# Weight rows in another order in every expert block, and the fullest expert one place forward

## The chip, the cores and the metric

The kernel runs on one core of one Trainium2 chip. The metric is the device time of one execution in microseconds (us). The engines of the core: PE (TensorE, matrix products), DVE (VectorE), ACT (ScalarE), POOL (GpSimd), SP (SyncE, which issues most DMAs); 16 DMA engines move the data.

## The reference

One layer of a decoder for 536 tokens: a mixer stage (state-space model and short convolution), then a mixture of 32 experts of which each token takes four, then a last norm. The change lies in the experts alone:

```
logits = (x2 @ w_router + b_router).astype(jnp.float32)
top_v, top_i = lax.top_k(logits, TOP_K)
gates = jax.nn.softmax(top_v, axis=-1)
...
gu = xe @ w_gate_up[e] + b_gate_up[e]
gate, up = gu[:, :D_FF], gu[:, D_FF:]
gate = jnp.minimum(gate, SWIGLU_LIMIT)
up = jnp.clip(up, -SWIGLU_LIMIT, SWIGLU_LIMIT)
h = gate * jax.nn.sigmoid(SWIGLU_ALPHA * gate) * (up + 1.0)
return h @ w_down[e] + b_down[e]
```

Each expert has 8 MB of gate-up weights (1024 x 2048) and 4 MB of down weights (1024 x 1024) in float32. A token's sum is its four experts' rows by their gates.

## The kernel before

**Blocks.** After the mixer and the router (up to about 270 us) come 33 positions, one block each. The experts are ranked by their number of tokens, except that expert 0 is rank 0. A *wide* block holds up to 128 tokens of one expert, a *small* one up to 64, a *quarter* up to 32. `pos_rank` says which rank stands at which position: wide (0); seven pairs of small and wide (1 to 14, `EARLY`); eight pairs of wide and small (15 to 30, `LATE`); then rank 1, the fullest expert, in a wide block (31) and its tokens beyond 128 in a quarter (32, `MAIN`), which uses the weights that are already there. So 17 wide, 15 small and one quarter.

**A wide block** splits each weight into a high and a low part to get float32 exactness out of three fast products. It has 24 units. Units 0 to 15 are the gate-up product: 8 weight rows k of 128 x 2048, each in two halves; units 16 to 23 are the down product's 8 rows. For each unit ACT copies the weights rounded (`split`, L1958: w_hi), DVE subtracts (L2314: w_lo), PE makes six products (`products`, L2125). There are 6 slots for split units, so ACT runs at most 6 units ahead. The order is (j % 8, j // 8): half 0 of all eight rows, then half 1 of all (`at`); only the first block goes row by row, both halves in turn. When a half is summed, ACT and DVE make h of it (`gated`, L1977, and `swiglu`, L2332 and L2335), PE transposes it (`h_transposes`, L2115), ACT and DVE split it. The transposes of half 0 stand ahead of unit 12 (in the first block of unit 16), those of half 1 ahead of unit 18; at unit 20 come the next block's x transposes (L2108) and biases.

**A small block** multiplies float32 directly with the tokens' two 64-wide groups side by side (`small_gate_up`, L2181: 16 units, half 0 of rows 0 to 7, then half 1; `small_down`, L2192: 8 rows). At row 4 of the down part it does the x transposes and biases of the next block.

**Loads.** There is one buffer for gate-up (`ring_lo`) and one for down (`ring_hi`, the tile w_out), so the next expert's weights go where the present ones lie. SP issues 8 loads per expert: four of 2 MB (rows 2j and 2j+1, both halves) and four of 1 MB (down). Each waits until its rows are used: behind a wide block until DVE has split 10, 12, ..., 24 units (L1836), behind a small one until PE counts 1 to 8 in `s_used` (the semaphore m_par in the listings), raised after half 1 of rows 1, 3, 5, 7 and after down rows 1, 3, 5, 7. SP's DMAs run in one queue (q1) and move in the order of issue. Ahead of an expert's loads SP issues its bias rows.

**Tokens.** POOL gathers the next block's tokens (L1883) and adds the finished block's rows to the sums in memory (L1891, called scatter here), both in queue q0.

Of the kernel before, what the change touches and what calls it, by code (L numbers as in the profile page):

```python
# [25 lines left out]
KD = D // P  # L26
# [14 lines left out]
E = 32  # L41
# [8 lines left out]
EARLY, LATE = 7, 8  # L50
PAIRS = EARLY + LATE
MAIN = 2 * PAIRS + 2
NPOS = MAIN + 1
SMALL_RANK = PAIRS + 2
NOVER = TOK * TOPK // Q_SLOTS + 1
Q_TILES = TOK // Q_SLOTS + 1
UNITS = 24
LOADS = 8
# [1041 lines left out]
def router(nc, a, scratch, stack, sb, sem, bank, keep, mid, tb):  # L1100
# [126 lines left out]
    def _(pool):  # L1227
# [10 lines left out]
        late = pos_rank_i[:, 1 + 2 * EARLY:MAIN - 1].rearrange("p (i a) -> p a i", a=2)  # L1238
# [5 lines left out]
        g.iota(pos_rank_i[:, MAIN - 1:NPOS], pattern=[[0, 2]], base=1, channel_multiplier=0)  # L1244
# [488 lines left out]
def experts(nc, a, out, scratch, stack, sb, sem, bank, keep, mid, tb, landed):  # L1733
# [49 lines left out]
    def at(j, first):  # L1783

        return (j // 2, j % 2) if first else (j % KD, j // KD)

    def raw(j, first=False):

        if j < 16:
            k, half = at(j, first)  # L1790
            return gu[:, k, :, half, :]
        return ring_hi[:, j - 16, :].rearrange("p (u n) -> p u n", u=2)
# [29 lines left out]
    def _(sp):  # L1822
# [10 lines left out]
        def load_behind_wide(e, q, lq, small=False, first=False):  # L1833
# [11 lines left out]
        load_behind_wide(expert_at(sp, 1), 1, 0, True, first=True)  # L1845
# [8 lines left out]
        bias_rows_small(expert_at(sp, MAIN), MAIN)  # L1854
# [3 lines left out]
        overflow(sp, lambda b: load_behind_small(over_expert(sp, b), b + NPOS, b + PAIRS, True))  # L1858
# [17 lines left out]
    def _(pool):  # L1876
# [59 lines left out]
        gather(MAIN, 4)  # L1936
        added(MAIN - 2)
        scatter(MAIN - 1, 1)
        added(MAIN - 1)
        gather(NPOS, 4)  # L1940
        more = more_blocks(pool)
        scatter(MAIN, 0, 4)
        added(MAIN)
# [4 lines left out]
    def _(act):  # L1948
        def split(q, lq, j, first=False):

            k, half = at(j, first)
            if j >= 16 and j % 2 == 0:
                act.wait_ge(landed[j // 2 - 4], 16 * q + 16)
            elif j < 16 and half == 0 and k % 2 == 0:
                act.wait_ge(landed[k // 2], 16 * q + 16)
            if not first or j >= SLOTS:
                act.wait_ge(s["w_used"], UNITS * lq + (j + 1 - SLOTS))
            nc.scalar.activation(high(j), raw(j, first), ACT.Copy).then_inc(s["w_hi"], 1)  # L1958
# [14 lines left out]
        def gated(q, lq, half, used):  # L1973
            act.wait_ge(s["w_used"], UNITS * lq + used)
# [18 lines left out]
        def wide(q, side, lq, next_parts):  # L1993
            for j in range(SLOTS, UNITS):
                if j == 13:
                    gated(q, lq, 0, 8)
                elif j == 17:
                    take_h(q, 0)
                elif j == 20:
                    gated(q, lq, 1, 16)  # L2000
                elif j == 22:
                    take_h(q, 1)
                split(q, lq, j)
            wide_end(q, side, lq, next_parts)

        def wide_first():

            for j in range(1, UNITS):
                if j == 20:
                    gated(0, 0, 0, 15)  # L2010
                elif j == 21:
                    gated(0, 0, 1, 16)
                elif j == 22:
                    take_h(0, 0)
                elif j == 23:
                    take_h(0, 1)
                split(0, 0, j, first=True)
            wide_end(0, 0, 0, 2)

        def wide_end(q, side, lq, next_parts):  # L2020
# [12 lines left out]
        def small(q, side, sq, lq):  # L2033
# [9 lines left out]
            split(q + 1, lq, 0)  # L2043
            split(q + 1, lq, 1)
            take_x(q + 1)
            split(q + 1, lq, 2)
            split(q + 1, lq, 3)
            act.wait_ge(t["s_used"], t0["s_used"] + LOADS * sq + LOADS)
            take_y(q, side, [512])
            split(q + 1, lq, 4)  # L2050
            split(q + 1, lq, 5)

        def quarter(q, sq):
# [5 lines left out]
            take_y(q, 0, [256])  # L2059
            take_x_quarter(q + 1)  # L2060

        act.sem_inc(s["y_free"], 1)
        wide_first()
# [8 lines left out]
        wide(MAIN - 1, 1, PAIRS + 1, 4)  # L2072
        quarter(MAIN, PAIRS)
        overflow(act, lambda b: quarter(b + NPOS, b + PAIRS + 1))
# [21 lines left out]
    def _(pe):  # L2096
# [21 lines left out]
        def products(lq, j, first_block=False):  # L2118

            k, half = at(j, first_block)  # L2120
# [33 lines left out]
        def wide(q, lq, e_next, next_parts, first=False):  # L2154
            pe.wait_ge(s["x_lo"], lq + 1)
            for j in range(UNITS):
                if j == 6:
                    select(e_next, q + 1)
                if j == (16 if first else 12):
# [16 lines left out]
                products(lq, j, first)  # L2176
# [27 lines left out]
        def quarter(q, sq, loads, e_next):  # L2204

            pe.wait_ge(t["x_s"], t0["x_s"] + sq + 1)
            for k in range(KD):
# [9 lines left out]
                if k == 3:  # L2217
# [16 lines left out]
            x_transposes(q + 1, 4)  # L2234

        def small(q, sq, e_next):

            pe.wait_ge(t["x_s"], t0["x_s"] + sq + 1)
            for k in range(KD):
                if k % 2 == 0:  # L2240
                    pe.wait_ge(landed[k // 2], 16 * q + 16)
                small_gate_up(sq, 0, k)
                if k == 2:
                    select(e_next, q + 1)
            for k in range(KD):
                if k == 3:
                    pe.wait_ge(s["y_free"], q + 1)
                    small_h_transposes(q, 0)
                small_gate_up(sq, 1, k)
            pe.wait_ge(s["h_hi"], 2 * q + 1)  # L2250
            for k in range(KD):
                if k % 2 == 0:
                    pe.wait_ge(landed[4 + k // 2], 16 * q + 16)
# [4 lines left out]
                if k == 4:  # L2258
# [3 lines left out]
                small_down(k)  # L2262

        def over(b):
            set_bias_quarter(b + NPOS)
            quarter(b + NPOS, b + PAIRS + 1, b + NPOS, over_expert(pe, b + 1))

        wide(0, 0, expert_at(pe, 1), 2, first=True)
        with pe.Fori(0, EARLY - 1) as i:
            small(2 * i + 1, i, expert_at(pe, 2 * i + 2))  # L2270
# [220 lines left out]
```

## Time and profile before

| | |
|---|---|
| median of 3 runs | 1361.11 us (1359.87 to 1364.28) |
| profiled execution, its own time | 1362.96 us |
| its span, first to last instruction | 1361.2 us |
| mean granted TensorE clock | 0.975 of full |
| PE busy | 1252.1 us, 92% |
| DVE busy | 830.2 us, 61% |
| ACT busy | 604.5 us, 44% |
| weights and other data by q1 | 435.28 MB, 78.5% of 16 engines' span |
| by q0 | 21.30 MB, 6.7% |

Busy time is the sum of an engine's instructions; a busy PE isn't PE at its peak, since matmuls overlap. The DMA share is the mean busy share of the 16 DMA engines, and it can read a little over 1 in a short window. All times in the views are counted from the span's start.

### The profile page before, as it was taken

The page shows a single profiled execution, that of the slowest core. Times are in us where ns is not written, and L with a number is a line of the kernel's source. Part 1 is how long each engine was busy: PE and PEld are TensorE (multiplying, and loading weights), DVE is VectorE, ACT ScalarE, POOL GpSimd, SP SyncE. Part 2 cuts the span into 40 slices and gives each one's busy share as a digit, 9 for nine tenths or more (in the row PEclk, how much of TensorE's full clock was granted, in tenths as well). Part 3 has the DMA queues.
Part 4 walks back from the last instruction along what each step waited for, and adds up shares of the span by engine and source line. Part 5 has one row for each costly group of instructions (what it writes and reads, how often), then busy time and mean ns, then how long its engine had stood idle before and what let it go on. Part 6 is the DMA issues. An engine that isn't in the chain of part 4 may idle for free.

```text
span 1361.2 us, 19018 instructions
## 1 busy us (share of the span) xinstructions
PE 1252.1 (92%) x6184; PEld 804.1 (59%) x6185; DVE 830.2 (61%) x1352; ACT 604.5 (44%) x826; POOL 140.9 (10%) x157
## 2 busy tenths in 40 slices
PE   7999999889898989989898999989898989998992
PEld 5888854464646464646465865565656464746461
DVE  3896668682828273746465956474738383837373
ACT  4011342472626363544445845362636262636352
POOL 8100020010010101001010000000000001010100
PEclk9999999889999999999999999999999999999996
DMA  9610276498999999999999999999999999999924
GB/s 320 86 36 1 80 258 254 154 344 324 416 408 419 406 417 399 421 398 417 396 393 404 400 383 417 391 415 389 411 396 417 386 418 392 421 388 423 395 95 145
DMA packets 67331, 457.12 MB, mean 336 GB/s; under 512 B 15917, under 2 KB 19509, under 8 KB 34521
## 3 DMA queue, kind: packets, MB, share of 16 engines
q1 hardware_dynamic: 56344, 435.28, 78.5%
q0 software_dynamic: 10944, 21.30, 6.7%
q8 instruction: 24, 0.39, 0.1%
q14 instruction: 19, 0.15, 0.0%
HBM read 440.26 MB, written 23.50 MB: 341 GB/s over the span
## 4 chain that ended last, share of the span: by engine, by line
PE 41%; DMA 21%; DVE 11%; issue 4%; ACT 2%; DVEq 0%; SPq 0%; ACTq 0%; POOLq 0%
PE bank L2125 21%; DMA ring_lo<-in_w_gate_up 20%; PE bank L2181 16%; DVE w_lo L2314 7%; PE bank L2115 1%; ACT w_hi L1958 1%; DVE cmix L2335 1%; DVE cmix L2332 1%; PE bank L2108 1%; PE bank L2211 1%; PE bank L2201 0%; ACT cmix L1977 0%; PE bank L2229 0%; PE bank L2150 0%; DMA x<-token_sums 0%
## 5 line engine op out<-in xcount | busy, mean ns | idle before, releaser
L2314 DVE TENSOR_TENSOR w_lo<-ring_lo,w_hi 128x1024 fp32r<-128x1024 f32 x271 | 316.1, 1219 | 140.7 <-ACT w_hi L1958 140.7
L1958 ACT ACTIVATE w_hi<-ring_lo 128x1024 fp32r<-128x1024 f32 x271 | 268.1, 1049 | 122.9 <-DMA ring_lo<-in_w_gate_up 110.2
L2125 PE MATMUL bank<-w_hi,x_hi 128*128 128x512 f32 x544 | 179.4, 412 | 50.2 <-DVE w_lo L2314 47.7
L2181 PE MATMUL bank<-ring_lo,x_s 128*64 128x512 f32 x960 | 215.9, 597 | 0.0
L2125 PE MATMUL bank<-w_lo,x_hi 128*128 128x512 f32 x544 | 172.6, 399 | 0.0
L2125 PE MATMUL bank<-w_hi,x_lo 128*128 128x512 f32 x544 | 171.4, 397 | 0.0
L2314 DVE TENSOR_TENSOR w_lo<-w_out,w_hi 128x1024 fp32r<-128x1024 f32 x136 | 160.1, 1216 | 2.6 <-ACT w_hi L1958 2.4
L2125 PEld LDWEIGHTS bank<-w_hi,x_hi 128*128 128x128 f32 x544 | 100.3, 194 | 88.2 <-DVE w_lo L2314 55.4
L1958 ACT ACTIVATE w_hi<-w_out 128x1024 fp32r<-128x1024 f32 x136 | 138.4, 1054 | 11.3 <-PE bank L2125 11.3
L2181 PEld LDWEIGHTS bank<-ring_lo,x_s 128*64 128x64 f32 x960 | 64.9, 137 | 118.8 <-issue 116.6
L1891 POOL DMA_INDIRECT token_sums<-ymix,row_cur x33 | 52.4, 1588 | 735.8 <-ACT ymix L1988 735.8
L2125 PEld LDWEIGHTS bank<-w_lo,x_hi 128*128 128x128 f32 x544 | 105.0, 193 | 23.3
L2125 PEld LDWEIGHTS bank<-w_hi,x_lo 128*128 128x128 f32 x544 | 104.6, 192 | 23.3
L2340 DVE TENSOR_SCALAR cmix<-bank 128x256 f32<-128x256 f32 x30 | 12.7, 424 | 165.3 <-ACT cmix L2040 165.3
L2192 PE MATMUL bank<-w_out,h_s 128*64 128x512 f32 x480 | 112.2, 598 | 0.0
L2125 PE MATMUL bank<-w_hi,h_hi 128*128 128x512 f32 x272 | 88.3, 406 | 2.1 <-DVE h_lo L2327 2.1
L2125 PE MATMUL bank<-w_lo,h_hi 128*128 128x512 f32 x272 | 84.7, 393 | 0.0
L2125 PE MATMUL bank<-w_hi,h_lo 128*128 128x512 f32 x272 | 84.3, 391 | 0.0
L2040 ACT ACTIVATE cmix<-bank 128x256 f32<-128x256 f32 x30 | 11.5, 384 | 151.8 <-PE bank L2181 151.8
L1988 ACT ACTIVATE ymix<-bank,gate_cur 128x512 f32<-128x512 f32 (+1 forms) x50 | 32.0, 675 | 93.3 <-PE bank L2125 87.8
L2294 DVE TENSOR_REDUCE sel<-bank 128x2 f32<-128x6 f32 x33 | 5.4, 164 | 107.6 <-PE bank L2101 105.7
L553 PE MATMUL bank<-hT,ring_lo 128*128 128x272 f32 x224 | 69.6, 392 | 0.0
(443 smaller groups left out, 1409.7 us busy)
## 6 DMA issues: line engine op xcount, KB each, us to landing
ring_lo<-in_w_gate_up SPq DMA_DIRECT2D x128, 2048.0 KB, 12.9
w_out<-in_w_down SPq DMA_DIRECT2D x128, 1024.0 KB, 17.3
ring_lo<-in_w_in SPq DMA_DIRECT2D x3, 2048.0 KB, 21.1
w_out<-in_w_out SPq DMA_DIRECT2D x2, 2048.0 KB, 8.9
x<-in_x_prompt SPq DMA_DIRECT2D x6, 512.0 KB, 11.8
bias<-bias_rows SPq DMA_DIRECT2D x132, 3.0 KB
ring_lo<-in_w_in SPq DMA_DIRECT2D x2, 1024.0 KB, 11.1
token_sums<-x SPq DMA_DIRECT2D x4, 512.0 KB
```

The source lines that it names most:

```text
L553: last = nc.tensor.matmul(hi[:, 0:REST], w_k(ORDER[n], k), hT[:, k, HALF:TOK], start=(k == 0), stop=(k == KD - 1))
L1891: nc.gpsimd.indirect_dma_start(row_parts["acc", parts], bass.IndirectOffsetOnAxis(ap=row_cur[:, side:side + 1].bitcast(U32), axis=0), yo[: ...
L1958: nc.scalar.activation(high(j), raw(j, first), ACT.Copy).then_inc(s["w_hi"], 1)
L1988: last = nc.scalar.activation(yo[:, h * 512:h * 512 + n], bank[4 + h][:, 0:n], ACT.Copy, scale=gate_cur[:, side:side + 1])
L2108: last = nc.tensor.transpose(bank[6 + k // 4][:, (k % 4) * P:(k % 4 + 1) * P], xg[:, k * P:(k + 1) * P], ident[:])
L2115: last = nc.tensor.transpose(bank[6 + half][:, k * P:(k + 1) * P], h_sb[:, c:c + 2 * P - 1:2], ident[:])
L2125: last = nc.tensor.matmul(bank[b + u][:], v[:, k, :], part(j)[:, u, :], start=(j == 16 and first), stop=(k == KD - 1 and part is high and ...
L2181: last = nc.tensor.matmul(bank[2 * half][64 * u:64 * u + 64, :], x_s[:, k % 4, 64 * (k // 4):64 * (k // 4) + 64], gu[:, k, :, half, 256 * ...
L2192: last = nc.tensor.matmul(bank[4][64 * u:64 * u + 64, :], h_s[:, 2 * half + c, 64 * u0:64 * u0 + 64], ring_hi[:, k, 512 * u:512 * u + 512] ...
L2211: last = nc.tensor.matmul(bank[0][32 * c:32 * c + 32, :], x_s[:, k % 2, 32 * (k // 2):32 * (k // 2) + 32], gu[:, k, :, c // 2, 256 * (c % ...
L2314: v.tensor_tensor(low(j), raw(j, first), high(j).bitcast(F32), ALU.subtract).then_inc(s["w_lo"], 1)
L2332: v.tensor_scalar(u_sb, bank[2 * half + 1][:], LIMIT + 1.0, 1.0 - LIMIT, ALU.min, ALU.max).then_inc(s["clip"], 1)
```

## The change

`SWEEP` sets one order for all gate-up products: rows 0 to 3 with both halves in turn (units 0 to 7), then half 0 of rows 4 to 7, then half 1 of rows 4 to 7. Wide blocks, small blocks and the first block use it. With it, the points at which SP may load move: behind a wide block after 4, 8, 14, 16, 18, 20, 22 and 24 units; behind a small one `s_used` still counts from half 1 of the odd rows, which now comes after units 4, 8, 14 and 16. Half 0 of a wide block is summed after unit 12 instead of 8, so ACT's and DVE's work on it moves from ahead of split 13 to ahead of split 17, and its transposes from unit 12 to 14. The first block's own version goes.

The places: `LATE` is 7; position 29 is a wide block of rank 16 (`EXTRA`), 30 the fullest expert's wide block (`TOP`), 31 its quarter (`REST_OF_TOP`), 32 a small block with the expert of fewest tokens (`FINAL`). There are still 17 wide, 15 small and one quarter.

```diff
-EARLY, LATE = 7, 8
+EARLY, LATE = 7, 7
...
+SWEEP = [(k, half) for k in range(4) for half in range(2)] + [(k, half) for half in range(2) for k in range(4, 8)]
...
-                sp.wait_ge(s["w_lo"], UNITS * lq + (4 + 4 * j if first and j < 4 else 10 + 2 * j))
+                sp.wait_ge(s["w_lo"], UNITS * lq + (4, 8, 14, 16, 18, 20, 22, 24)[j])
...
-        bias_rows_small(expert_at(sp, MAIN), MAIN)
+        load_behind_wide(expert_at(sp, TOP), TOP, PAIRS + 1)
+        bias_rows_small(expert_at(sp, REST_OF_TOP), REST_OF_TOP)
+        load_behind_small(expert_at(sp, FINAL), FINAL, PAIRS, True)
         sp.wait_ge(keep["bd_added"], 16 * NT)
...
             for j in range(SLOTS, UNITS):
-                if j == 13:
-                    gated(q, lq, 0, 8)
-                elif j == 17:
+                if j == 17:
+                    gated(q, lq, 0)
+                elif j == 20:
                     take_h(q, 0)
-                elif j == 20:
-                    gated(q, lq, 1, 16)
-                elif j == 22:
+                elif j == 21:
+                    gated(q, lq, 1)
+                elif j == 23:
                     take_h(q, 1)
...
-                if j == (16 if first else 12):
+                if j == 14:
                     h_transposes(q, 0)
...
-            for k in range(KD):
-                if k % 2 == 0:
-                    pe.wait_ge(landed[k // 2], 16 * q + 16)
-                small_gate_up(sq, 0, k)
...
+            for k, half in SWEEP:
+                if half == 0 and k % 2 == 0:
+                    pe.wait_ge(landed[k // 2], 16 * loads)
+                if half == 1 and k == 7:
                     pe.wait_ge(s["y_free"], q + 1)
                     small_h_transposes(q, 0)
-                small_gate_up(sq, 1, k)
+                small_gate_up(sq, half, k)
...
-        wide(MAIN - 1, PAIRS + 1, expert_at(pe, MAIN), 4)
-        quarter(MAIN, PAIRS, MAIN, over_expert(pe, 0))
+        wide(EXTRA, PAIRS + 1, expert_at(pe, TOP), 1)
+        wide(TOP, PAIRS + 2, expert_at(pe, REST_OF_TOP), 4)
+        quarter(REST_OF_TOP, PAIRS, REST_OF_TOP, expert_at(pe, FINAL), 2)
+        small(FINAL, PAIRS + 1, FINAL, over_expert(pe, 0), 4)
```

PE in a small block, gate-up part, before. landed0 to landed3 are the four 2 MB loads; two products make a unit; the rows of L2101, left out, choose the next block's tokens, and L2201 transposes h of half 0:

```order
L2181 MATMUL bank<-ring_lo,x_s 64x512 [waits landed0]
L2181 MATMUL bank<-ring_lo,x_s 64x512 x3
L2181 MATMUL bank<-ring_lo,x_s 64x512 [waits landed1]
...
L2181 MATMUL bank<-ring_lo,x_s 64x512 [waits landed2]
...
L2181 MATMUL bank<-ring_lo,x_s 64x512 [waits landed3]
L2181 MATMUL bank<-ring_lo,x_s 64x512 x9
...
L2201 MATMUL bank<-ident,cmix 128x128 [waits e_h]
L2201 MATMUL bank<-ident,cmix 128x128
L2181 MATMUL bank<-ring_lo,x_s 64x512 x10
```

The same place now:

```order
L2182 MATMUL bank<-ring_lo,x_s 64x512 [waits landed0]
L2182 MATMUL bank<-ring_lo,x_s 64x512 x5
...
L2182 MATMUL bank<-ring_lo,x_s 64x512 [waits landed1]
L2182 MATMUL bank<-ring_lo,x_s 64x512 x7
L2182 MATMUL bank<-ring_lo,x_s 64x512 [waits landed2]
...
L2182 MATMUL bank<-ring_lo,x_s 64x512 [waits landed3]
L2182 MATMUL bank<-ring_lo,x_s 64x512 x9
...
L2202 MATMUL bank<-ident,cmix 128x128 [waits e_h]
L2202 MATMUL bank<-ident,cmix 128x128
L2182 MATMUL bank<-ring_lo,x_s 64x512 x2
```

Four units now hang on each of the first two loads instead of two, and both halves of their rows are done before the third load is asked for; the transposes stand ahead of the last unit instead of five units before the end.

SP at the end of the program, before: behind the last expert's loads come the quarter's bias rows and the final norm's weights.

```order
L1080 ISA [waits m_par]
L1080 DMA w_out<-in_w_down 128x2048
...
L1090 ISA [waits e_bias_used]
L1090 DMA bias<-bias_rows 3x2x256
...
L1856 DMA x<-in_norm_final 128x1024 [waits bd_added]
```

The same place now, from the last load of `TOP` (which waits on e_w_lo, so on a wide block):

```order
L1082 ISA [waits e_w_lo]
L1082 DMA w_out<-in_w_down 128x2048
...
L1092 ISA [waits e_bias_used]
L1092 DMA bias<-bias_rows 3x2x256
...
L1082 ISA [waits m_par]
L1082 DMA ring_lo<-in_w_gate_up 128x4096
...
L1082 DMA w_out<-in_w_down 128x2048
L1858 DMA x<-in_norm_final 128x1024 [waits bd_added]
```

A whole expert's loads, which wait on m_par (`s_used`, here counted by the quarter), now stand behind the last wide block and ahead of the final norm's weights.

## Rows read from the trace of the kernel before

**Rows 1.** The page: PE over the span; DMA busy tenths in 40 slices.

```profile
PE 1252.1 (92%) x6184; PEld 804.1 (59%) x6185; DVE 830.2 (61%) x1352; ACT 604.5 (44%) x826; POOL 140.9 (10%) x157
...
DMA  9610276498999999999999999999999999999924
```

**Rows 2.** Windows: length, busy us by engine, TensorE's clock, DMA share, GB/s.

```profile
444.92:509.47 64.55, 60.02 (x285) 36.55 (x286) 37.08 (x47) 30.54 (x38) 5.40 (x4) 1.00 1.01 412
704.63:804.96 100.33, 96.61 (x453) 66.75 (x455) 70.97 (x84) 59.47 (x70) 8.42 (x6) 0.98 1.00 403
```

**Rows 3.** Chain that ended last, 640 to 740 us: start, length, what.

```profile
654.25 19.07 DMA ring_lo<-in_w_gate_up
...
685.58 5.50 PE bank L2125 x24
...
704.63 2.73 PE bank L2181 x12
...
719.64 19.02 DMA ring_lo<-in_w_gate_up
```

**Rows 4.** Timeline, small block to wide block: start, length, engine, instructions [idle before].

```profile
713.91 6.07 SPq L1080 DMA_DIRECT2D ring_lo<-in_w_gate_up  x4
...
723.79 2.00 ACT L1958 ACTIVATE w_hi<-ring_lo 128x1024 fp32r<-128x1024 f32 x2 [0.89 <-DMA ring_lo<-in_w_gate_up]
...
728.49 0.74 PE L2125 MATMUL bank<-w_hi,x_hi 128*128 128x512 f32 x2
...
738.68 6.74 ACT L1958 ACTIVATE w_hi<-ring_lo 128x1024 fp32r<-128x1024 f32 x7 [3.10 <-DMA ring_lo<-in_w_gate_up]
...
741.05 0.74 PE L2125 MATMUL bank<-w_hi,x_hi 128*128 128x512 f32 x2 [1.97 <-DVE w_lo L2314]
```

**Rows 5.** Windows around the starts of small blocks; 460 to 472 between them.

```profile
451.00:457.00 6.00, 6.00 (x30) 1.95 (x26) 0.85 (x2) 0.77 (x2) 0.00 (x0) 1.00 1.02 318
460.00:472.00 12.00, 12.00 (x61) 5.87 (x58) 6.76 (x8) 6.13 (x9) 0.34 (x1) 1.00 1.01 433
777.00:783.00 6.00, 6.00 (x32) 4.83 (x31) 5.81 (x11) 4.88 (x6) 1.19 (x1) 1.00 0.93 307
810.00:818.00 8.00, 8.00 (x40) 2.76 (x38) 0.85 (x2) 0.77 (x2) 0.27 (x1) 1.00 0.82 247
1006.00:1012.00 6.00, 6.00 (x30) 2.07 (x28) 0.85 (x2) 0.77 (x2) 0.00 (x0) 1.00 0.80 248
```

**Rows 6.** Timeline: first product of the second of two wide blocks.

```profile
769.88 0.61 PE L2125 MATMUL bank<-w_hi,x_hi 128*128 128x512 f32 x2
```

**Rows 7.** DMA queues, 451 to 457 us: packets, MB, share of 16 engines.

```profile
q0 software_dynamic: 270, 0.89, 57.9%
```

**Rows 8.** Timeline of PE in the first block, and the first small one.

```profile
299.20 0.74 PE L2115 MATMUL bank<-ident,cmix 128*128 128x128 f32 x4 [1.02 <-DVE cmix L2335]
...
302.05 1.22 PE L2125 MATMUL bank<-w_hi,h_hi 128*128 128x512 f32 x2 [2.10 <-DVE h_lo L2327]
...
316.15 2.80 PE L2181 MATMUL bank<-ring_lo,x_s 128*64 128x512 f32 x12
```

**Rows 9.** DMA issues, 310.0 to 310.2, then 325.4 to 325.6: us to landing.

```profile
w_out<-in_w_down SPq DMA_DIRECT2D x1, 1024.0 KB, 9.7
...
ring_lo<-in_w_gate_up SPq DMA_DIRECT2D x1, 2048.0 KB, 8.7
```

**Rows 10.** DMA issues, 1202.7 to 1202.9 us: the first load for position 29.

```profile
ring_lo<-in_w_gate_up SPq DMA_DIRECT2D x1, 2048.0 KB, 8.5
```

**Rows 11.** Timeline of the quarter: gate-up, down, and the next x.

```profile
1321.52 3.64 PE L2211 MATMUL bank<-ring_lo,x_s 128*32 128x512 f32 x32
...
1331.60 5.35 PE L2229 MATMUL bank<-w_out,h_s 128*32 128x256 f32 x64 [0.53 <-ACT h_s L2057]
...
1337.61 0.38 ACT L1971 ACTIVATE x_s<-bank 128x256 f32<-128x256 f32 x1
```

More of the change, by code:

```diff
@@ L1935, in _ @@
             scatter(2 * i + (2 * EARLY + 2), 0, 2)
[L1936 to L1939, printed above, removed]
+        gather(TOP)
+        added(EXTRA - 1)
+        scatter(EXTRA, 1)
+        gather(REST_OF_TOP, 4)
+        added(EXTRA)
+        scatter(TOP, 0)
+        gather(FINAL, 2)
+        added(TOP)
+        scatter(REST_OF_TOP, 1, 4)
+        added(REST_OF_TOP)
         gather(NPOS, 4)
         more = more_blocks(pool)
-        scatter(MAIN, 0, 4)
-        added(MAIN)
+        scatter(FINAL, 0, 2)
+        added(FINAL)
         overflow(pool, over, more)
@@ L2058, in quarter @@
             act.wait_ge(t["s_used"], t0["s_used"] + LOADS * sq + LOADS)
-            take_y(q, 0, [256])
-            take_x_quarter(q + 1)
+            take_y(q, side, [256])
+            if next_parts == 2:
+                take_x_small(q + 1)
+            else:
+                take_x_quarter(q + 1)
         act.sem_inc(s["y_free"], 1)
-        wide_first()
+        for j in range(1, SLOTS):
+            split(0, 0, j, first=True)
+        wide(0, 0, 0, 2)
         with act.Fori(0, EARLY - 1) as i:
@@ L2071, in _ @@
             small(2 * i + (2 * EARLY + 2), 0, i + EARLY, i + (EARLY + 2))
-        wide(MAIN - 1, 1, PAIRS + 1, 4)
-        quarter(MAIN, PAIRS)
-        overflow(act, lambda b: quarter(b + NPOS, b + PAIRS + 1))
+        wide(EXTRA, 1, PAIRS + 1, 1)
+        wide(TOP, 0, PAIRS + 2, 4)
+        quarter(REST_OF_TOP, 1, PAIRS, 2)
+        small(FINAL, 0, PAIRS + 1)
+        overflow(act, lambda b: quarter(b + NPOS, 0, b + (PAIRS + 2), 4))
         def square(q):
@@ L2152, in set_bias_small, with wide @@
             last.then_inc(s["bias_used"], 1)
-        def wide(q, lq, e_next, next_parts, first=False):
+        def wide(q, lq, e_next, next_parts):
             pe.wait_ge(s["x_lo"], lq + 1)
@@ L2175, in wide @@
                         set_bias_quarter(q + 1)
-                products(lq, j, first)
+                products(lq, j)
         def small_gate_up(sq, half, k):
@@ L2202, in small_h_transposes, with quarter @@
             last.then_inc(s["hT_psum"], 1)
-        def quarter(q, sq, loads, e_next):
+        def quarter(q, sq, loads, e_next, next_parts):
             pe.wait_ge(t["x_s"], t0["x_s"] + sq + 1)
@@ L2252, in small @@
                 if k % 2 == 0:
-                    pe.wait_ge(landed[4 + k // 2], 16 * q + 16)
+                    pe.wait_ge(landed[4 + k // 2], 16 * loads)
                 if k == 3:
@@ L2353, in next_slots, with wide @@
                 part_row(sq, parts)
[L2355 to L2370 removed]
+        def wide(q, side, lq, e_next, base, next_parts, next_sq=None, blocks_back=2):
             pick(e_next, base, next_parts)
@@ L2417, in _ @@
         for j in range(1, SLOTS):
-            split(0, j, first=True)
-        wide_first(expert_at(dve, 1))
+            split(0, j)
+        wide(0, 0, 0, expert_at(dve, 1), zero[:, 0:1], 2, 0, blocks_back=0)
         with dve.Fori(0, EARLY - 1) as i:
```

163 lines of the change are left out of this document (76 added, 87 removed).

## The prediction

> **What bounds the kernel now.** I read the page first: the DMA line of the 40 slices stands at 9 (90% or more) all through the expert stage, and only the last two slices fall off [rows 1]. So I asked for the windows between the starts of small blocks, one pair (small, then wide) each. A pair takes 64.55 us and the stretch with two wide blocks in a row 100.33; PE is busy for 60.02 and 96.61 of it, DMA's share is 1.01 and 1.00 [rows 2]. PE and DMA are both nearly full, so the question is which waits for which, and the chain answers: in each pair it goes from the fourth weight load of a wide block (19 us of DMA) through that block's products and the small block's gate-up to that small block's own issue of the next loads [rows 3]. Each expert's weights lie in one buffer, so a load waits until the block before has used its slot, and a wide block waits for its loads.
>
> The hand-over of one pair shows how. The small block starts at 704.63. The four 2 MB loads of the next wide block are issued after its units 10, 12, 14 and 16 of 16, the first at 713.91, 9.3 us in [rows 3, 4]. The fourth, after the last unit, starts at about 719.6: a unit costs (719.6 - 704.6) / 16 = 0.94 us. ScalarE's waits for the loads end at 723.79 and, three loads later, 738.68: 4.96 us per 2 MB [rows 4]. The wide block's first product comes at 728.49, so a small block holds PE for 23.9 us. A wide unit takes 5.50 / 4 = 1.375 us [rows 3], and each load feeds only two units, as the first half goes through all eight weight rows first. So PE waits at every load, last until 741.05, 2.4 us behind the landing [rows 4].
>
> While a small block runs and the next loads aren't issued yet, the weight stream runs dry. Saturated, it moves 433 GB/s at a share of 1.01; in the lull of an early pair 318 GB/s, of a late pair 248, in the two-wide stretch 307 and 247 [rows 5].
>
> **What the change does, and the sum.** The chain is made of loads, so I follow the first load's landing (L0) of each wide block.
>
> (1) Earlier release. In a wide block the first two loads are released after units 4 and 8 instead of 10 and 12, in a small one too; the rest as before. The first load behind a small block is issued 4 x 0.94 = 3.8 us after its start instead of 9.3. In a steady pair, with L0 at T: PE starts at T+2.4; a load now feeds four units (5.5 us) and lands each 4.96, so PE keeps going. Units 10 and 11 need the fourth load, T + 14.9 + 2.4 = 17.3, where PE would be at 2.4 + 10 x 1.375 = 16.2: about 1 us of wait. A wide block whose weights are there takes from 769.88 to the small block at 804.96, 35.1 us [rows 2, 6]. So the small block starts at T+38.4 and issues at T+42.2, while the stream, with the rest of the first expert (24.8 us at 4.96 per 2 MB) and the second (12 MB, 29.8 us), is busy up to T+54.6 at the least. It never runs dry; the wide block ends behind the stream instead of the stream behind the small block.
>
> What a filled lull is worth I bound from both sides. By bytes: length x (1 - rate / 433), that is 1.6 us in an early pair, 2.6 in a late one, 1.7 and 3.4 in the two-wide stretch [rows 5]. By busy share against 1.01: 0, 1.2, 0.5 and 1.5 us. The difference is the gathers and scatters (queue q0), which in the early lull hold the engines for 57.9% of 6 us [rows 7]: beside weights they either cost that again or slip in between. I see no row that decides, and take the middle: 0.8, 1.9, 1.1 and 2.5. Between L0 of the first wide block behind a small one (position 2) and L0 of position 29 lie six early lulls, the two of the two-wide stretch and six late ones: 6 x 0.8 + 1.1 + 2.5 + 6 x 1.9 = 19.8 us; by bytes 30, by share 9.5.
>
> The Trainium skill speaks to this choice: "Perfetto Trace Analysis", section Identifying the Most-Contended Engine, says to judge DMA by how much of HBM's rate is used and not by occupancy, since 16 engines make occupancy misleading. The early lull agrees, with a share of 1.02 at 318 GB/s beside 1.01 at 433 [rows 5]. By that rule the term is 30 us and the whole 10 us better than my sum; by occupancy it is 9.5 and 10 us worse.
>
> (2) The first block. Its order had both halves end together, so the transposes and the products behind them waited for h, 1.02 and 2.10 us, and the small block began at 316.15 [rows 8]. Now the 16 gate-up units end at about 299.2 as before, and eight units (11.0), the block's transposes and biases (estimate 1.8, from 0.5 to 0.9 each) follow without these waits: 312.0. Its loads come from a full stream, the last landing at about 310.1 + 9.7 = 319.8; before, the next load was issued at 325.5 and landed 8.7 later, at 334.2 [rows 9]. Now it is issued at 315.8, before the stream ends, and lands at 319.8 + 4.96 + 0 to 3.5 us for the gather and scatter (57.9% of 6 [rows 7]), say 1.8: 326.6. Gain 7.5. PE is then late for some two pairs (59.0 a pair against 63.7), which costs the stream nothing, since releases stay ahead of it.
>
> (3) The end. L0 of position 29 was 1202.8 + 8.5 = 1211.3 [rows 10]; now 1211.3 - 7.5 - 19.8 = 1184.0. Before, wide 29, small 30, wide 31 and the quarter followed, the last matmul ending at 1331.60 + 5.35 = 1336.95 [rows 11]: 125.6 us behind. Now two wides, the quarter and a small: 2.4 + 1.0 + 35.1 to 1222.5, 35.1 to 1257.6, the quarter and the taking of the next x 1337.99 - 1321.52 = 16.5 to 1274.1, the small block 23.9 less about 1.4 (estimate) for the next block's transposes and biases, which it no longer has: 1296.6, 112.6 us behind. Gain 13.0. The swap alone adds a wait: the last expert's loads now stand behind the quarter's slots. The first goes at 1257.6 + 1.8, the fourth only after the second weight pair of the quarter's down part, 1331.60 + 1.34 - 1321.52 = 11.4 us in, 1269.0 [rows 11]. With 2 us from issue to data (estimate: 8.5 less the 4.96 of the transfer, and some of it is gathers) and a free stream, the 12 MB land by about 1259.4 + 2 + 29.8 = 1291, with the scatters 1293; the last is needed at 1294. So it just hides; each microsecond later is paid in full.
>
> (4) Behind the last matmul came 1361.2 - 1336.95 = 24.3 us of eviction, scatter and final norm; the last y is twice as wide, 0.2 more (estimate). The final norm's weights are loaded behind the last expert, some 10 us before their use.
>
> Sum: 7.5 + 19.8 + 13.0 - 0.2 = 40 us, a span of 1321. The profiled execution (1362.96) lies 1.9 above the median of the runs, so against the median, 1361.1 - 40 = **1321 us**.
>
> **Rivals.** *The lulls only move.* If a gather or scatter beside weights costs the stream all that the lull cost, term (1) is nought and the start and the end remain: 1321 + 20 = 1341, with losses in part 1331 to 1346. For it: the early share of 1.01 [rows 2]. Against: the late lulls, where the share falls to 0.80 [rows 5]. *Better than bytes*: gathers slip in wholly and the first pairs gain more: 1300 to 1310. *PE waits for h, slower than before.* The transposes of the first half now stand two units (2.75 us) behind the half's last product instead of four, and a wait there holds all products behind it, on PE and so the slots and loads. The nearest row is the first block, where the place was that of use: 3.1 us in all [rows 8]. A steady pair hides 63.7 + 2.4 - 62.3 = 3.8 us (a small block ends at T + 62.3). It turns slower only where a wide block loses 3.8 + 40 / 15 = 6.5 us or more; at 8 us, 1321 + 15 x 4.2 = 1384. *Nothing happens:* SyncE's loads stand in one queue, and one late wait ahead of the first (the bias rows') holds all; then 1361.
>
> **How the numbers follow.** Forecast with its two bounds (1311 to 1331): 0.70; lulls only move: 0.15; better than bytes: 0.07; nothing: 0.04; slower: 0.04. The range 1308 to 1340 leaves out most of the third, half of the second and the last two, some 2 in 10. About 0.3% is what a measurement of this kernel tells from no change. Faster by more: 0.93, within it: 0.03, slower: 0.04.
>
> **What will show it.** Right: L0 waits of ScalarE in a wide block shrink to one short wait; pairs of 63 to 64 us; DMA at 400 to 420 GB/s without dips at a small block's start; the first small block at 312; the last matmul some 113 us behind L0 of position 29, and no wait of the last small block for weights. Wrong: pairs still at 64.5 with a full share (lulls moved), PE waits on DVE ahead of the transposes of several us a block, or the last small block waiting for its down weights.

## The result, and the profile after

The changed kernel takes 1354.38 us (median; 1353.96 to 1356.17) against 1361.95 of the kernel before in the same comparison: a ratio of 0.9947, 95% interval 0.9927 to 0.9966. It is faster, but by 7.6 us where 40 were forecast; 1354 lies outside the range of 1308 to 1340. The span fell from 1361.2 to 1352.4 us, by 8.8.

The page after, to be laid beside [rows 1]: PE, and DMA busy tenths. DMA stands at 9 as before, and all that the new end did was to move the two emptier slices.

```profile
PE 1251.8 (93%) x6184; PEld 808.7 (60%) x6185; DVE 828.7 (61%) x1352; ACT 609.2 (45%) x826; POOL 145.9 (11%) x159
...
DMA  9610176399999999999999999999999999999194
```

Windows from one small block's start to the next, columns as in [rows 2]: two early pairs, the two-wide stretch, a late pair. They last about as long as the 64.55 and 100.33 of [rows 2], or longer, where the sum had pairs of 63 to 64. Of the twelve pairs up to position 28 the first two, in which PE makes up for being late, take 60.5 and 62.7 us, the one behind the two-wide stretch 63.3, and the other nine 64.4 to 65.9.

```profile
436.06:501.95 65.89, 60.93 (x284) 37.80 (x286) 37.07 (x47) 30.52 (x38) 5.89 (x4) 0.97 1.01 415
631.94:696.84 64.90, 60.82 (x285) 37.83 (x286) 37.00 (x47) 30.52 (x38) 5.88 (x4) 0.97 1.00 411
696.84:797.70 100.86, 96.53 (x453) 66.71 (x455) 71.19 (x84) 59.52 (x70) 8.65 (x6) 0.98 1.00 405
...
1055.02:1119.48 64.46, 61.19 (x285) 37.72 (x286) 36.92 (x47) 31.36 (x38) 5.88 (x4) 0.97 0.99 406
```

The start of it went as foretold. Timeline of PE in the first block, to [rows 8]: the waits of 1.02 and 2.10 us are 0 and 0.49, and the first small block starts at 312.75.

```profile
300.12 0.73 PE L2126 MATMUL bank<-w_hi,h_hi 128*128 128x512 f32 x2 [0.49 <-DVE h_lo L2333]
...
312.75 2.80 PE L2182 MATMUL bank<-ring_lo,x_s 128*64 128x512 f32 x12
```

The first loads for position 2 and for position 29: their issue on SP, and from the list of DMA issues the us to landing, as in [rows 9, 10].

```profile
316.95 3.79 SPq L1082 DMA_DIRECT2D ring_lo<-in_w_gate_up  x2
...
1188.56 11.22 SPq L1082 DMA_DIRECT2D ring_lo<-in_w_gate_up  x4
...
ring_lo<-in_w_gate_up SPq DMA_DIRECT2D x1, 2048.0 KB, 10.1
...
ring_lo<-in_w_gate_up SPq DMA_DIRECT2D x1, 2048.0 KB, 15.7
```

They land at 316.95 + 10.1 = 327.05 and 1188.56 + 15.7 = 1204.3; before at 325.5 + 8.7 = 334.2 and 1202.8 + 8.5 = 1211.3 [rows 9, 10]. Both are some 7 us earlier. The landings of the first load of a wide block, worked out from the trace the same way all along:

```
position        2       8      14      21      29
before      334.2   528.0   723.8   953.4  1211.4
after       327.0   522.6   717.6   946.8  1204.3
gain          7.2     5.5     6.2     6.6     7.1
```

So the first block's 7.2 us stay, and the twelve pairs and the two-wide stretch behind it add nothing. This was the place where 19.8 us were expected.

**Where the engines part.** The trace holds 16 rises of the semaphore of each load. I take them as the arrivals of its parts on the 16 DMA engines; the trace doesn't number the engines. "Landed" in the lists above is the last of the 16. The us from the first to the last arrival, for the first load of a wide block, tell what the mean share hides (e2 to e10 are the experiments below):

```
position                       2     6    10    14    21    27
before                       2.0   2.0   2.5   2.9   2.5   1.5
after                        2.9   7.5   8.6   9.5  10.2   9.5
e3 before, rows dealt out    1.8   2.0   1.6   1.0   0.6   0.4
e2 after, rows dealt out     2.4   2.8   5.4   6.6   5.0   6.6
e9 dealt out by eights       2.6   4.6   9.5   9.9   9.6   9.6
e5 after, late release       2.7   4.0   4.5   4.6   4.5   4.0
e10 = e2, short bias rows    2.2   3.6   4.6   4.7   4.5   6.3
e4 after, no token rows      2.4   0.4   0.4   0.6   0.4   0.3
```

After the change some engines run ahead of others, at first further in each pair, until they are some 10 us ahead, which is two whole loads at 4.96 us each. A wide block starts on a load only when all 16 parts are there. In a late pair one sees the engines that are ahead run dry at the small block's start, while the first load, issued at 1059.15, lands 16.6 us later. Windows of 3 us after, columns as above: from 1058 the engines are busy for 0.73 on average, from 1061 they are full again.

```profile
1055.02:1058.02 3.00, 3.00 (x20) 1.02 (x21) 0.02 (x1) 1.26 (x2) 0.70 (x1) 1.00 0.84 350
1058.02:1061.02 3.00, 3.00 (x16) 1.00 (x18) 0.36 (x2) 0.00 (x0) 1.92 (x2) 1.00 0.73 209
1061.02:1064.02 3.00, 3.00 (x18) 1.00 (x16) 0.00 (x0) 0.00 (x0) 0.00 (x0) 1.00 1.03 363
...
1082.02:1085.02 3.00, 3.00 (x9) 2.39 (x8) 3.00 (x4) 2.57 (x4) 2.07 (x1) 0.53 1.00 423
```

My theory (S) from this: a pair lasts as long as its fullest DMA engine has work, lull or not; the engines differ by the token rows. A block with n tokens has them in partitions 0 to n - 1, so the engines that serve these partitions move all rows. The lull was the time in which the other engines waited for them. Rivals: A, all engines are equally full and token rows just cost what they cost; B, PE's waits for h, which did grow, set the pair. PE's waits, us in total, times, longest, first two of before, then the three longest of the expert stage after. The wait for split weights (w_lo) is gone, the wait for h (cmix) has grown, and those for x (x_lo, and the gathered rows in ymix) have come:

```profile
PE bank L2125 <- DVE w_lo L2314: 47.7, 30, 2.1
PE bank L2115 <- DVE cmix L2335: 15.5, 23, 1.0
...
PE bank L2116 <- DVE cmix L2341: 25.0, 14, 2.6
PE bank L2126 <- DVE x_lo L2326: 15.2, 11, 2.5
PE bank L2109 <- DMA ymix<-ffn_in,idx_next: 9.8, 8, 3.5
```

### The profile page after: what moved, and what is told of

The parts are those of the page before. It is cut to its first block, busy times and chain, and to the rows that moved or that the text cites. A ratio compares the mean times of both kernels' runs of the same rounds, so it can differ in the third digit from the quotient of the medians.

```text
span 1352.4 us, 18891 instructions
## 1 busy us (share of the span) xinstructions
PE 1251.8 (93%) x6184; PEld 808.7 (60%) x6185; DVE 828.7 (61%) x1352; ACT 609.2 (45%) x826; POOL 145.9 (11%) x159
## 4 chain that ended last, share of the span: by engine, by line
PE 42%; DMA 21%; DVE 9%; issue 4%; ACT 4%; DVEq 0%; SPq 0%; ACTq 0%; POOL 0%; POOLq 0%
PE bank L2126 24%; DMA ring_lo<-in_w_gate_up 19%; PE bank L2182 14%; DVE w_lo L2320 6%; ACT w_hi L1965 3%; PE bank L2116 1%; DMA ymix<-ffn_in,idx_next 1%; PE bank L2193 1%; DVE cmix L2338 1%; PE bank L2109 1%; DVE cmix L2341 1%; ACT cmix L1984 0%; DVE h_lo L2333 0%; PE bank L2202 0%; DMA x<-token_sums 0%
## 5 line engine op out<-in xcount | busy, mean ns | idle before, releaser
L1893 POOL DMA_INDIRECT token_sums<-ymix,row_cur x33 | 57.5, 1744 | 763.8 <-ACT ymix L1995 763.8
L2126 PEld LDWEIGHTS bank<-w_hi,x_hi 128*128 128x128 f32 x544 | 103.4, 198 | 49.2 <-issue 25.7
```

The costliest lines, as they stand in the source:

```text
L1893: nc.gpsimd.indirect_dma_start(row_parts["acc", parts], bass.IndirectOffsetOnAxis(ap=row_cur[:, side:side + 1].bitcast(U32), axis=0), yo[: ...
L2126: last = nc.tensor.matmul(bank[b + u][:], v[:, k, :], part(j)[:, u, :], start=(j == 16 and first), stop=(k == KD - 1 and part is high and ...
```

## The experiments

**e1, the order alone.** The row order and release points of the change with the old positions: `LATE = 8`, `MAIN` and the old end.

> The new row order and the new release points alone; positions and end as before the change. My prediction's sum gives 1361 - 7.5 - 19.8 = 1334 us for it. Theory now (the filled lulls give nothing, only the first block's hand-over does): 1361 less the 9.1 us by which the second last small block starts earlier in the changed kernel (1184.43 against 1193.55), so 1352, 1349 to 1355. If the change of the end were what eats the gain, this kernel would be clearly faster than the changed one (1354), by 5 us or more.

Measured: 1352.49 us, ratio 0.9932 (0.9911 to 0.9952). So all of the gain lies in the order and its release points. The new end is 1.9 us worse than the old one or, as the intervals overlap, the same; it didn't eat a gain. Two of its pairs, 65.0 and 65.2 us (a third takes 63.3):

```profile
500.12:565.12 65.00, 61.04 (x283) 37.59 (x282) 36.99 (x47) 31.45 (x38) 5.89 (x4) 0.97 1.01 413
...
924.81:989.99 65.18, 60.87 (x283) 37.77 (x282) 37.10 (x47) 30.54 (x38) 5.89 (x4) 0.97 0.98 402
```

**e2 and e3, token rows dealt out.** The table that says which rank of a block's tokens goes to which partition is permuted, so that 16 consecutive ranks fall on 16 different engines, by either of two ideas of which partitions an engine serves (`by_four` is the table cut into runs of four partitions); e2 on the changed kernel, e3 on the one before.

```diff
+        for q in range(2):
+            for v in range(2):
+                g.iota(by_four[0][:, q, v], pattern=[[8, 2], [1, 4], [32, 4]], base=4 * q + 16 * (v ^ q), channel_multiplier=0)
+                g.iota(by_four[1][:, q, v], pattern=[[0, 2], [1, 4], [16, 4]], base=4 * q + 8 * (v ^ q), channel_multiplier=0)
...
```

> The changed kernel, but a block's tokens are not put into partitions 0, 1, 2, ... in order; they are dealt out over all 16 groups of partitions, so that each DMA engine moves about the same number of token rows whatever the block's fill. Theory S (the stream goes at the pace of its fullest DMA engine; token rows lie on some engines alone): the spread of the 16 arrivals of one load, which grew from 1.3 to about 10 us in the changed kernel, stays under 4 us, a pair takes 62.5 to 64 us instead of 65, the whole 1325 to 1345. Rival A (all engines are equally full, token rows cost what they cost): no change, 1351 to 1357. Rival B (PE waits for h behind the moved transposes, and that sets the pair): no change either, 1351 to 1357.

> The kernel before the change, with the same dealing out of tokens over the partitions. Theory S: here the lull at the start of a small block lets the fullest engine catch up in each pair, so the arrivals of a load lie 2 to 3 us apart anyway; the fullest engine still sets when the stream is through, so each pair gains some of what e2 gains, 0.5 to 1.5 us: 1340 to 1355. Rival A: 1359 to 1364. If S holds, e2 must gain more against its own base than e3 does, since only there nothing else than the fullest engine sets the pair.

Measured: e2 1333.31 us, ratio 0.9790 (0.9771 to 0.9809); e3 1342.94, ratio 0.9869 (0.9850 to 0.9887). The same bytes in the same DMAs, 21 us less in e2, and 18.5 us less in e3 than in the kernel before. Both times lie in their ranges, but the arrivals in e2 don't: up to 6.6 us apart in the table, where I had expected under 4 (e10 looks into that). Pairs of e2, an early and two late ones:

```profile
434.39:499.00 64.61, 60.80 (x283) 37.81 (x283) 37.01 (x47) 30.56 (x38) 5.88 (x4) 0.97 1.01 415
1038.91:1102.37 63.46, 60.97 (x283) 37.79 (x282) 37.10 (x47) 30.66 (x38) 5.87 (x4) 0.97 1.01 419
976.80:1038.91 62.11, 59.55 (x283) 36.54 (x282) 37.02 (x47) 30.91 (x38) 5.50 (x4) 1.00 1.01 419
```

A and B are out: the transposes stand where they stood, and the late pairs lost 2.2 us on average (64.5 to 62.3) by rows alone. Two pairs of e3:

```profile
444.01:508.65 64.64, 59.98 (x284) 36.55 (x283) 37.10 (x47) 30.54 (x38) 5.41 (x4) 1.00 1.01 412
1051.72:1114.54 62.82, 59.68 (x284) 36.62 (x283) 37.01 (x47) 30.54 (x38) 5.39 (x4) 1.00 1.01 413
```

A rival that I hadn't listed is that PE waits for the gathered rows themselves, and that these come sooner when they are dealt out. PE's waits for a gather between 312 and 1200 us, first in the changed kernel, then in e2, fell by 3.4 us of the 21, and the kernel before has none, yet e3 gains its 18.5:

```profile
PE bank L2109 <- DMA ymix<-ffn_in,idx_next: 6.3, 7, 1.4
...
PE bank L2116 <- DMA ymix<-ffn_in,idx_next: 2.9, 4, 1.4
```

e3 also shows whose time the late lull was. It issues its loads as late as the kernel before, but in the 6 us that [rows 5] has at a share of 0.80 and 248 GB/s (from 6.3 us behind a small block's start) its engines are full:

```profile
994.90:1000.90 6.00, 6.00 (x30) 2.07 (x28) 0.85 (x2) 0.77 (x2) 0.00 (x0) 1.00 1.01 330
```

In both kernels the early pairs gain less (63.2 to 64.6 us from the third pair to the sixth), with a share of 1.01: there the mean itself is full. So even with evened engines the filled lull gives little: from the first small block to the last but one of the same position (28) e2 takes 852.5 us and e3 861.9, and of these 9.4 the first two pairs alone give 6.1 (60.5 and 62.0 against 64.2 and 64.4). Counted by loads, from position 2 to position 29, it is 857.8 against 860.7 us.

**e9, which partitions one engine serves.** As e2, but rank r goes to partition 8 (r mod 16) + r / 16.

```diff
+        g.iota(tb["iota_s"][:].bitcast(I32).rearrange("p (g i) -> p g i", i=8), pattern=[[1, 16], [16, 8]], base=0, channel_multiplier=0)
...
```

> As e2, but the tokens are dealt over the 16 runs of 8 neighbouring partitions only: a block with 64 tokens or fewer in a wide block fills partitions 0 to 3 of each run first, in a small block with 32 or fewer the same in each half. This asks which partitions one DMA engine serves. Trainium skill, DMA: Bandwidth & Descriptors, section The descriptor swizzle: engine = 8 x (partition / 64) + (partition / 4) mod 8, so that an engine serves two runs of four, 32 partitions apart; by that, the even engines carry most rows here, and the kernel is about as slow as the changed one: 1348 to 1357, with the arrivals of a load 8 to 11 us apart. If an engine serves 8 neighbouring partitions, it is as even as e2: 1329 to 1337, arrivals 3 to 8 us apart.

Measured: 1356.01 us, ratio 0.9967 (0.9953 to 0.9981), arrivals nearly 10 us apart, both as the rule had it. All that e2 gained is lost again. An even spread over partitions isn't one over engines, and the rule of the Trainium skill that is given there (DMA: Bandwidth & Descriptors, The descriptor swizzle) is borne out. Its pairs, 65.01 four times in a row early on, one of the four at a clock of 1.00, the others at 0.97:

```profile
500.03:565.04 65.01, 59.62 (x284) 36.54 (x283) 37.00 (x47) 30.66 (x38) 5.88 (x4) 1.00 1.01 416
1054.41:1119.31 64.90, 60.90 (x284) 37.76 (x283) 37.31 (x47) 30.72 (x38) 5.66 (x4) 0.97 0.98 402
```

**The price worked out.** Packets of the trace, time on one engine: 16 KB of weights 611 ns; a 4 KB row 159 ns when gathered and 327 ns when scatter-added; a 2 KB half row 85 and 176 ns. A pair's weights are 25.17 MB / 16 / 16 KB = 96 packets an engine, 58.7 us. An engine with eight rows of a wide block adds 8 x 0.486 = 3.9, with eight half rows of a small one 8 x 0.261 = 2.1: 64.7 us for the fullest engine (estimate), against 64.0 to 65.2 measured in the late pairs of both kernels but for one of 63.3. The mean engine has less. Queues in the pair from 1055.02 after: packets, MB, share of 16 engines.

```profile
q1 hardware_dynamic: 2377, 25.31, 93.2%
q0 software_dynamic: 512, 0.85, 5.7%
```

5.7% of 64.46 is 3.7 us; with the weights' 58.7 that makes 62.4 (estimate), against 62.3 on average in e2. The prices are those of the common packet: q1's share of 93.2% is 60.1 us, so some packets took longer, and these sums are good to a microsecond or two.

**e4 and e6, without rows.** The bound on the row numbers of scatter-adds and gathers (e4), or scatter-adds alone (e6), is set to 0, so that all rows but row 0 are skipped; for a scatter-add:

```diff
-                                         yo[:, 0:D // parts], None, bounds_check=parts * TOK - 1, oob_is_err=False,
+                                         yo[:, 0:D // parts], None, bounds_check=0, oob_is_err=False,
```

> The changed kernel with the token rows of the gathers and scatter-adds of the expert stage left out (the DMAs are issued, but all rows but row 0 are skipped), so its result is not the layer's. Theory S and rival A: the weights alone take 25.17 MB / 433 GB/s = 58.1 us a pair, PE is busy for some 60, so a pair falls from 65 to 60 to 61.5 and the whole to 1295 to 1310. Rival B (PE waits for h): pairs stay at 64 to 65, the whole within 10 us of 1354.

> The changed kernel with the scatter-adds' rows left out (issued, but all rows but row 0 are skipped), the gathers kept; its result is not the layer's. In the trace a 4 KB row of a gather holds a DMA engine for 159 ns and a 4 KB row of a scatter-add for 327 ns. If the engines' time is what a pair pays, the scatter-adds are two thirds of what e4 took away (59 us): 1354 - 40 = 1314, 1306 to 1320. If rows cost by their bytes, half: 1325, 1320 to 1330.

Measured: e4 1295.06 us (ratio 0.9516, 0.9488 to 0.9544), e6 1301.86 (0.9551, 0.9536 to 0.9567). Two pairs of e4, then two of e6:

```profile
433.02:493.56 60.54, 59.55 (x283) 36.55 (x282) 37.02 (x47) 31.51 (x38) 5.46 (x4) 1.00 1.00 417
1013.41:1073.92 60.51, 59.49 (x284) 36.55 (x283) 36.92 (x47) 31.51 (x38) 5.45 (x4) 1.00 1.00 416
```

```profile
433.67:494.19 60.52, 59.53 (x284) 36.55 (x283) 37.00 (x47) 31.44 (x38) 5.40 (x4) 1.00 1.01 424
1017.04:1078.32 61.28, 59.52 (x283) 36.54 (x282) 37.01 (x47) 31.15 (x38) 5.38 (x4) 1.00 1.01 421
```

60.5 us is what PE needs for a pair in the new order, with the waits for h that are left there (13.7 us from 312 to 1200, against 27.0 in the changed kernel): B is out a second time. e6 missed its expectation, 1306 to 1320: I had split the 59 us of e4 by the rows' times, but they end at PE's 60.5, and with the gathers alone the fullest engine needs about that much (58.7 + 8 x 0.159 + 8 x 0.085 = 60.6, an estimate); prices under a floor don't add up.

**e5, the early release undone.** The loads wait as before the change, the order stays.

```diff
-                sp.wait_ge(s["w_lo"], UNITS * lq + (4, 8, 14, 16, 18, 20, 22, 24)[j])
+                sp.wait_ge(s["w_lo"], UNITS * lq + 10 + 2 * j)
...
-            if half == 1 and k % 2 == 1:
+            if SWEEP.index((k, half)) in (9, 12, 13, 15):
```

> The changed kernel with its row order, first block and end, but the first two loads are released as late as before the change (10 and 12 units in a wide block, 10 and 13 in a small one), so the lull at a small block's start is back. Theory S (a pair lasts as long as its fullest DMA engine has work, lull or not): steady pairs of 64.5 to 65.3 us as in both kernels, arrivals of one load 2 to 4 us apart instead of 10, and of the first block's gain only the earlier end of the block is left: first load for position 2 at 312.8 + 9.3 + 8.5 = 330.6 instead of 327.0 (before: 334.3), so 3.6 us slower than the changed kernel: 1358, 1355 to 1361. By my prediction's own term for the lulls it would be 19.8 us slower than a kernel with early release.

Measured: 1360.03 us, ratio 0.9982 (0.9972 to 0.9991). Steady pairs as in the changed kernel, with the lull:

```profile
507.92:573.00 65.08, 60.84 (x284) 37.76 (x283) 37.18 (x47) 30.54 (x38) 5.88 (x4) 0.97 1.01 411
1061.56:1126.27 64.71, 60.84 (x283) 37.86 (x283) 37.01 (x47) 30.55 (x38) 5.88 (x4) 0.97 0.98 403
```

So early release is worth some 5 us in all (3.6 expected), and at the start alone: the first load for position 2 lands at 333.2 us (330.6 expected), 6.2 behind the changed kernel, and that for position 29 at 1210.6, 6.3 behind. The arrivals lie mostly 4 to 6 us apart, more than the 2 to 4 expected; the pause in issuing evens them only in part here.

**e7 and e8, the end.** e7 is e2 with the old positions and end; e8 is e2 with one wait more:

```diff
             for j in range(LOADS):
+                if rows_first and j == 1:
+                    sp.wait_ge(s["x_in"], 16 * q + 16)
...
```

> e2's dealing out of tokens and the new row order, with the positions and the end of the kernel before the change. e1 against the changed kernel says that the old end is 1.9 us better: 1333.3 - 1.9 = 1331, and with the 3 us that the dealing out saved between the last small block and the end in e3 (100.8 against 103.6) 1328: 1326 to 1333. If the new end is worth its 13 us once the engines are even: 1340 or more.

> e2 with one wait more: of the last expert's loads all but the first are held back until the gather of its tokens has landed. Theory: that gather took 14.9 us because it shares the DMA engines with 12 MB of weights, and the last small block waits for it. Beside one 2 MB load it should land 5 to 7 us after its issue; then the weights set the end (10 MB behind the gather at 4.96 us per 2 MB), and the last matmul comes 5 to 7 us earlier: 1327, 1325 to 1331. If the gather is slow by itself, the loads just start later: 1338 or more.

Measured: e7 1330.38 us, ratio 0.9760 (0.9739 to 0.9780), the fastest kernel here that computes the layer, and faster than the kernels before and after by 24 us or more; e8 1333.11, ratio 0.9787 (0.9770 to 0.9805), no gain over e2, where 1325 to 1331 was expected. A late pair of e7:

```profile
1102.43:1164.44 62.01, 59.52 (x284) 36.56 (x283) 37.01 (x47) 30.92 (x38) 5.54 (x4) 1.00 1.01 416
```

In e8 the gather landed after 8.6 us (5 to 7 expected) instead of 14.9 and the small block began 15.0 us after the quarter instead of 20.9 in e2, but then it stood for its weights, 5.9 us in all. From the list of issues and the chain of e8:

```profile
ymix<-ffn_in,idx_next POOLq DMA_INDIRECT x1, 8.6
...
1276.55 16.63 DMA ring_lo<-in_w_gate_up
1293.22 4.51 PE bank L2191 x20
```

So the gather's wait and the weights' trade against each other: 12 MB and the rows have to move between the quarter's start and the last small block's end, in whatever order.

**e10, what is left.** e2 with two columns of each bias row instead of 512.

```diff
-    return eng.dma_start(tb["bias"][32 * c:32 * c + 3, :], scratch["bias"][e, c])
+    return eng.dma_start(tb["bias"][32 * c:32 * c + 3, 0:2], scratch["bias"][e, c][:, 0:2])
...
```

> As e2, but each bias load brings two columns of its three rows instead of 512, so the biases of all experts but the first are wrong. In e2 the arrivals of a load still drift apart by some 0.7 us a pair. The bias rows, eight loads of three rows a pair, can go over three engines only. If they are what is left on the fullest engine, the drift falls under 0.4 us a pair and the kernel gains 3 to 8 us: 1326 to 1331. If the drift has another cause: 1331 to 1335 and the same drift.

Measured: 1329.65 us, ratio 0.9780 (0.9762 to 0.9797), whose interval overlaps e2's: not settled. The early drift went (3.6 us at position 6, 4.7 at 14, against 2.8 and 6.6 in e2), the late one stayed, 0.7 us a pair. The Trainium skill, "DMA: Bandwidth & Descriptors", section Why a DMA increments its semaphore by 16 and not by 1, says that a transfer runs on the largest number of engines that divides its rows, so three here, and on the lowest-numbered ones; that fits the early part, no trace here numbers the engines, and what drifts late stays open.

## Why the prediction was wrong, step by step

**What bounds the kernel.** "PE and DMA are both nearly full" was right, and so was the chain; but "DMA" was one pipe to me, and [rows 2] gave its mean. The lull was read as time in which nothing was asked of the engines. In early pairs it was full of token rows, and in late ones only the engines that were through stood idle.

**(1) Earlier release, 19.8 us: the step that failed.** The release came as worked out (the first load of position 29 at 1188.56, 4.1 us into its small block, for 3.8). What it gave from position 2 to 29 is 7.1 - 7.2 = -0.1 us. That stretch takes, in us from landing to landing:

```
rows in partitions 0 to n - 1    before 877.2   after 877.3   e1 877.0   e5 877.4
rows dealt out by eights         e9 878.4
rows dealt out over the engines  e3 860.7   e2 857.8   e7 857.8   e8 859.1   e10 854.1
rows left out                    e6 831.7 (scatter-adds)   e4 820.3 (both)
```

Row order and release points don't move it, with the lulls (before, e5) or without; what the rows ask of the engines does. "I see no row that decides, and take the middle": both ends, 9.5 by busy share and 30 by bytes, took an idle mean for time that the stream could win. In early pairs the engines were full, in part of token rows [rows 5, 7], so there was nothing; in late ones the idle fifth [rows 5] belonged to engines that were through with their part (with the rows dealt out, e3, there is none), which only run further ahead when they are fed (arrivals 10 us apart). Evening the engines doesn't bring the 19.8 us back either: e2 against e3 gives 2.9. The bounds should have reached to nought, as the rival "the lulls only move" did, at 0.15 in my chances. Its mechanism, rows that cost beside the weights what the lull cost, holds for the early pairs; what stood against it, the late share of 0.80, is explained by the uneven engines. Its time, 1331 to 1346, was missed because of the end.

The rule of the Trainium skill that I weighed ("Perfetto Trace Analysis", Identifying the Most-Contended Engine: go by HBM's rate, not by occupancy) would have given 30 us and was further off. The same page's section What "DMA-bound" means names single DMA engines as a bound, and "DMA: Bandwidth & Descriptors", The descriptor swizzle, says which partitions each one serves. The runs agree with both, though no trace here numbers the engines: by that rule rows in partitions 0 to n - 1 fill engines 0 to 7 first, and dealing them out by it is worth 21 us (e2), while a spread that is as even over the partitions, but by the rule not over the engines, gives nothing (e9).

**(2) The first block, 7.5 us.** Right in size: the small block starts at 312.75 for 312.0, the load lands at 327.05 for 326.6, a gain of 7.2. Part of that is luck: the 299.2 that the sum took for the end of the gate-up units was the start of the transposes behind their wait [rows 8], and the units had ended at 298.2; in the changed kernel they end at 299.6, with the first transposes among them. And the gain needs the early release: without it (e5) the load lands at 333.2, only 1.0 earlier than before.

**(3) The end, 13.0 us: mis-sized.** From the first load of position 29 to the last matmul it is 1323.19 + 4.47 - 1204.3 = 123.4 us, for 112.6 forecast and 125.6 before; the gain is 2.2. Even that isn't the new places' doing: from that load to the end of the span it is 148.1 us, before 149.8, and with the new order and the old places (e1) 147.9. The chain of waits after, at the end:

```profile
1287.44 14.69 DMA ymix<-ffn_in,idx_next
...
1302.27 0.64 PE bank L2109 x4
...
1303.58 4.49 PE bank L2182 x12
...
1323.19 4.47 PE bank L2193 x20
...
1329.22 3.76 DMA token_sums<-ymix,row_cur
```

And the waits of PE in the wide block at position 29, from the timeline:

```profile
1209.11 0.73 PE L2126 MATMUL bank<-w_hi,x_hi 128*128 128x512 f32 x2 [0.89 <-DVE x_lo L2326]
...
1230.63 0.74 PE L2116 MATMUL bank<-ident,cmix 128*128 128x128 f32 x4 [1.93 <-DVE cmix L2341]
...
1234.63 0.72 PE L2126 MATMUL bank<-w_hi,h_hi 128*128 128x512 f32 x2 [0.50 <-DVE h_lo L2333]
```

The 10.8 us too few are: 2.4 because the wide block begins 4.8 us behind its load instead of 2.4 (PE is still in the small block); 3.1 in the two wide blocks (1209.11 to the quarter at 1283.42), with 2.9 us of waits for h (0.48 of them in the second), where I had 1.0 for the fourth load, and the other 1.2 not traced; 3.7 from the quarter to the small block (20.2 for 16.5), where I took the time of the next x from [rows 11], when no weights were loading, while here its gather moves beside 12 MB of weights; 1.6 in the small block (24.1 for 22.5). That swap I did cost for the weights, and called it just hidden; for the gather I didn't. While the weights wait for the quarter, the DMA engines stand nearly idle, at a share of 0.26:

```profile
1246.00:1283.42 37.42, 36.94 (x176) 29.51 (x178) 30.91 (x37) 24.52 (x28) 2.77 (x2) 1.00 0.26 97
```

**(4) Behind the last matmul.** 24.7 us for 24.5. Right.

**The sum.** 7.2 - 0.1 + 2.2 - 0.4 = 8.9, and the span fell by 8.8. **PE waits for h:** the waits grew (25.0 us in all for 15.5), but the price of a pair didn't follow from them: in e2 they stay (21.7 us from 312 to 1200 for 23.0) and the pairs get shorter. Of the signs for right, the small block at 312 came true, and the last small block has no wait for weights (it waits for its gather instead); the pairs of 63 to 64 us and a stream without dips didn't come (209 GB/s at a late small block's start). Of those for wrong, "pairs still at 64.5 with a full share" came; no wait ahead of the transposes is longer than 2.6 us.

## What to carry to other kernels

A mean busy share over 16 DMA engines says nothing of the fullest one, and here it was that one that ended each load: before a lull is counted as free time, look at how far the arrivals of one load lie apart, and at which rows lie on which engine. If indirect row transfers fill only the first partitions of a tile, deal the rows out by the engines' partitions; here that was worth 18.5 to 21 us, two to three times what the reordering gave. And a term for which no row decides needs bounds that reach to nought.

## What the runs showed of the hardware

- A scatter-added row holds a DMA engine twice as long as a gathered one of the same size (4 KB: 327 against 159 ns), and leaving out the scatter-adds' rows alone took 52 us off (e6).
- The engines of one queue are not held together: the changed kernel's came apart by two whole 2 MB loads (10 us) and stayed so. With a pause in issuing in each pair they lie 1.5 to 4 us apart in the kernel before and mostly 4 to 6 in e5, and without token rows (e4) mostly under 1.
- PE stood for 1.86 us ahead of a wide block's first product, and in the window from 1082.02 (above) the granted clock was 0.53, so mostly at the lower level of 1.2 GHz:

```profile
1080.68 0.72 PE L2126 MATMUL bank<-w_hi,x_hi 128*128 128x512 f32 x2 [1.86 <-DVE x_lo L2326]
```

  Where DMA sets the pair this costs nothing: e9's early pairs last 65.01 us at a clock of 1.00 and of 0.97. In e2's late pairs, near PE's own 60.5, the pair at 0.97 lasts 63.46 and the one at 1.00 62.11; whether the clock made it longer, or a longer wait made the clock fall, isn't shown.
- Not separated here: whether a full engine or the partitions' way into the memory that it writes is what fills up, since rows that are dealt out move both.
